# Routing start of a streamed mixture of experts: first groups picked from the unsorted table, shared expert split up, fifth known expert, weight buffers freed in pieces, narrow attention masks

## The chip, the cores and the metric

The kernel runs on one core of a Trainium2 chip. The metric is device microseconds for one execution, first instruction to last output byte. PE below is TensorE (matrix products), DVE is VectorE, ACT is ScalarE, SP is the sync engine, whose queue issues all weight transfers here. One MiB is 1,048,576 bytes.

## What is computed

Two layers over 256 tokens of width 1024. Layer 0 mixes tokens with chunk-causal differential attention, layer 1 with a gated linear recurrence. After each stands a mixture of experts (MoE) and a layer norm:

```python
def route(xf, w_router, bias):
    scores = sigmoid(xf @ w_router)                 # 64 experts in 8 groups
    # top 4 groups by their two best (scores + bias), then top 8 experts in them
    ...
def moe(...):
    idx, w = route(xf, w_router, bias)
    y = routed_experts(xf, idx, w, w_gate_up, w_down) + swiglu(xf, ws_gate_up, ws_down)
```

Every expert has gate/up weights of 1024x512 (2 MiB) and down weights of 256x1024 (1 MiB), all float32. The MoE streams 64 of them per layer, plus one shared expert of the same size that all tokens use.

The attention mask lets a query see the keys of its own 64-token chunk and of earlier ones.

## The kernel before, in words

Everything is float32. A float32 matrix product appears in the trace as two records per matmul. Routing gives every expert a list of up to 64 (or 32) token slots. Experts are handled in *groups*: group 0 is experts 0 and 1, group 1 is experts 2 and 3 (the `FIXED = 4` known experts, whose weights are loaded before routing is done), and then 12 *turns* of five experts each, a turn being a group of three (weight slots 0, 1, 2) and a group of two (slots 3, 4). The five of a turn are looked up in `order`, the list of experts sorted by load, which exists only once routing has been worked out. Gate/up weights of slot 0 live in `stream[:, 0]`, its down weights in `stream[:, 1]`; slots 1 and 2 in `w_gu` and `w_dn`; slots 3 and 4 in `odd`. There is one buffer per slot, so a slot's next weights can be requested only when PE has used the present ones.

Each group goes through: `one_hot` (DVE builds the pick matrix from the slot table), `gather` (PE collects tokens), `turn_pick`, `gate_up` (PE), SiLU and product (ACT, DVE), `turn_hidden`, `down` (PE), `scatter` (PE adds into the PSUM sum). `first_groups` does groups 0 and 1 and prepares turn 0; `step` does one group of a turn; `steps(a, b)` loops over turns. `residual()` adds the scaled input after four turns.

Order at the start of an MoE on PE: transposes of x and router logits, shared expert gate/up for tokens 0 to 127 (L799), `positions` (L818 to L824, prefix sums of the chosen experts), more shared gate/up for tokens 128 to 255 in three portions with `turn_table` (L832) and `sort_table` (L839 to L842) between them, three gathers, `turn_shared` (L810), the fourth gather, then `first_groups`, in which `shared_down` (L861) stands ahead of the first `down` (L771).

SP's queue issues in order and blocks at each wait. In `load_first_turn` it waits for `order_ok`, reads five experts, waits for `sh_ps` (shared gate/up done, which frees slot 0), then for `gu_ps` (a group's gate/up done), `sdn_ps` (shared down done), `gu_ps` again, and `dn_ps` twice. `load_group` does later turns in the same way: three or two gate/up loads behind `gu_ps`, then the down loads behind `dn_ps`.

In attention `scores(h)` makes, for each of two maps of a head, a mask product (L617, 384 columns), a 128-column product (L618) and a 256-column product (L620); the latter two contract over 64 rows, rows 0 to 63 for map 0 and 64 to 127 for map 1.

## Time and profile before

| | |
|---|---|
| time, median of 3 runs | 1365.16 us (1365.01 to 1367.9) |
| the profiled execution's own time | 1364.61 us |
| its span, first to last instruction | 1362.7 us |
| PE busy | 1257.3 us (92%) |
| DVE busy / ACT busy | 290.9 us / 318.4 us |
| weight queue | 454.60 MB, 81.4% of 16 DMA engines' span |
| granted TensorE clock, mean | 0.963 |

The span is what the rows count from. Its difference from the execution's time (1.9 us) lies around it. A busy PE is not PE at its peak, and in the MoE it is busy most of the time while it is also waiting for weights now and then; which of the two sets the end has to be read stage by stage.

### The profile page before, as it was taken

The page shows a single profiled execution, that of the slowest core. Times are in us where ns is not written, and L with a number is a line of the kernel's source. Part 1 is how long each engine was busy: PE and PEld are TensorE (multiplying, and loading weights), DVE is VectorE, ACT ScalarE, POOL GpSimd, SP SyncE. Part 2 cuts the span into 40 slices and gives each one's busy share as a digit, 9 for nine tenths or more (in the row PEclk, how much of TensorE's full clock was granted, in tenths as well). Part 3 has the DMA queues.
Part 4 walks back from the last instruction along what each step waited for, and adds up shares of the span by engine and source line. Part 5 has one row for each costly group of instructions (what it writes and reads, how often), then busy time and mean ns, then how long its engine had stood idle before and what let it go on. Part 6 is the DMA issues. An engine that isn't in the chain of part 4 may idle for free.

```text
span 1362.7 us, 19218 instructions
## 1 busy us (share of the span) xinstructions
PE 1257.3 (92%) x7481; PEld 637.2 (47%) x7482; DVE 290.9 (21%) x662; ACT 318.4 (23%) x753; POOL 0.2 (0%) x4
## 2 busy tenths in 40 slices
PE   8998989999899898889899999999998998889886
PEld 3444454444344444444368654644443444444442
DVE  1223261111101101111215733511111111110113
ACT  1224131222122221122113431312221112222111
POOL 0000000000000000000000000000000000000000
PEclk9998889999899999998999999899999999999998
DMA  7354345999999999999865327569999999999994
GB/s 284 114 230 151 137 176 216 425 423 425 426 424 423 426 428 424 425 425 425 312 262 185 125 95 258 199 252 417 426 426 428 423 424 426 425 423 427 425 422 176
DMA packets 61595, 455.21 MB, mean 334 GB/s; under 512 B 5472, under 2 KB 5872, under 8 KB 28272
## 3 DMA queue, kind: packets, MB, share of 16 engines
q1 hardware_dynamic: 61552, 454.60, 81.4%
q8 instruction: 31, 0.51, 0.2%
q14 instruction: 12, 0.10, 0.0%
HBM read 453.54 MB, written 1.05 MB: 334 GB/s over the span
## 4 chain that ended last, share of the span: by engine, by line
PE 63%; DMA 31%; DVE 3%; ACT 1%; issue 1%; SPq 1%; PEldq 0%; PEld 0%; DVEq 0%
DMA odd<-in_moe_w_gate_up 27%; PE ps L746 21%; PE ps L542 10%; PE ps L771 6%; PE ps L553 4%; PE ps L569 4%; DMA w_gu<-in_moe_w_gate_up 4%; PE ps L715 3%; PE ps L782 3%; PE ps L799 2%; PE ps L873 1%; PE ps L861 1%; PE ps L1057 1%; PE ps L754 1%; SPq L413 1%
## 5 line engine op out<-in xcount | busy, mean ns | idle before, releaser
L1114 ACT ACTIVATE work<-ps 128x512 f32<-128x512 f32 (+3 forms) x252 | 119.7, 477 | 631.3 <-PE ps L746 454.7
L746 PE MATMUL ps<-odd,work 128*64 128x512 f32 x832 | 201.1, 639 | 41.7 <-DMA odd<-in_moe_w_gate_up 41.7
L746 PE MATMUL ps<-stream,work 128*32 128x512 f32 x768 | 174.4, 607 | 15.9 <-DMA w_gu<-in_moe_w_gate_up 13.6
L746 PE MATMUL ps<-w_gu,work 128*32 128x512 f32 (+1 forms) x832 | 188.6, 607 | 0.0
L542 PE MATMUL ps<-stream,xT 128*128 128x512 f32 x320 | 148.1, 615 | 3.5 <-ACT xT L1114 1.9
L746 PEld LDWEIGHTS ps<-odd,work 128*64 128x64 f32 x832 | 68.0, 146 | 161.9 <-issue 161.8
L1771 DVE TENSOR_TENSOR y_lo<-ps,y_hi 128x512 fp32r<-128x512 f32 x104 | 72.0, 692 | 312.0 <-ACT y_hi L1114 312.0
L1766 DVE SCALAR_TENSOR_TENSOR work<-work,small,ps 128x256 f32<-128x256 f32 x52 | 25.0, 481 | 504.6 <-ACT work L1114 469.8
L715 PE MATMUL ps<-pick,x_hi 128*128 128x256 f32 x416 | 113.8, 307 | 0.0
L715 PEld LDWEIGHTS ps<-pick,x_hi 128*128 128x128 f32 x416 | 78.9, 190 | 58.9 <-issue 58.9
L746 PEld LDWEIGHTS ps<-stream,work 128*32 128x32 f32 x768 | 51.3, 112 | 116.2 <-issue 114.3
L715 PE MATMUL ps<-pick,x_lo 128*128 128x256 f32 x416 | 103.3, 282 | 0.0
L771 PE MATMUL ps<-odd,work 128*64 128x512 f32 x416 | 100.3, 604 | 0.9 <-ACT work L1114 0.9
L1114 ACT ACTIVATE y_hi<-ps 128x512 fp32r<-128x512 f32 x104 | 62.2, 598 | 145.5 <-PE ps L771 145.5
L542 PEld LDWEIGHTS ps<-stream,xT 128*128 128x128 f32 x320 | 61.1, 197 | 74.4 <-issue 69.5
L771 PE MATMUL ps<-w_dn,work 128*32 128x512 f32 (+1 forms) x416 | 94.4, 595 | 0.0
L782 PE MATMUL ps<-y_hi,place 128*128 128x512 f32 x208 | 87.6, 421 | 0.6 <-DVE y_lo L1771 0.6
L771 PE MATMUL ps<-stream,work 128*32 128x512 f32 x384 | 87.0, 595 | 0.0
L782 PE MATMUL ps<-y_lo,place 128*128 128x512 f32 x208 | 82.4, 396 | 0.0
L715 PEld LDWEIGHTS ps<-pick,x_lo 128*128 128x128 f32 x416 | 79.1, 190 | 0.5 <-issue 0.5
L782 PEld LDWEIGHTS ps<-y_hi,place 128*128 128x128 f32 x208 | 39.1, 188 | 49.5 <-issue 40.2
L569 PE MATMUL ps<-stream,odd 128*128 128x512 f32 x128 | 58.5, 613 | 1.2 <-issue 0.8
(216 smaller groups left out, 1055.0 us busy)
## 6 DMA issues: line engine op xcount, KB each, us to landing
w_gu<-in_moe_w_gate_up SPq DMA_DIRECT2D x52, 2048.0 KB, 23.2
odd<-in_moe_w_gate_up SPq DMA_DIRECT2D x48, 2048.0 KB, 24.0
w_dn<-in_moe_w_down SPq DMA_DIRECT2D x52, 1024.0 KB, 27.2
odd<-in_moe_w_down SPq DMA_DIRECT2D x48, 1024.0 KB, 22.7
stream<-in_moe_w_gate_up SPq DMA_DIRECT2D x24, 2048.0 KB, 18.6
stream<-in_moe_w_down SPq DMA_DIRECT2D x24, 1024.0 KB, 25.1
stream<-in_hgrn_w_in SPq DMA_DIRECT2D x8, 2048.0 KB, 9.4
stream<-in_attn_w_in SPq DMA_DIRECT2D x5, 2048.0 KB, 8.7
```

What stands on the lines that cost most here:

```text
L413: sp.dma_start(gate_up_of(s), expert_gu(layer, e[s])).then_inc(gu_in[s], 16)
L542: t = pe.matmul(ps[:, unit_bank(n), :], xT[:, j, tt * P:(tt + 1) * P], w[:, j, :], start=(j == 0), stop=(j == J - 1))
L553: t = pe.matmul(ps[:, n % 4, i * SEQ:(i + 1) * SEQ], w[:, j, c:c + P], xT[:, j, :], start=(j == 0), stop=(j == J - 1))
L569: t = pe.matmul(ps[:, tt * HALVES + c, :], oT[:, h, tt * P:(tt + 1) * P], w[:, h, :], start=(h == 0), stop=(h == HEADS - 1))
L715: t = pe.matmul(ps[:, bank, i * 2 * P:(i + 1) * 2 * P].rearrange("p (u c) -> p u c", u=2), half[:, tt, j, :], pick[:, :, tt, :], start=(n ...
L746: t = pe.matmul(ps[a:b, bank, :], xg[:, u, j, a:b], gate_up_of(s)[:, j * BANK:(j + 1) * BANK], start=(j == 0), stop=(j == J - 1))
L771: t = pe.matmul(ps[a:b, 5 + 2 * half, :], hidT[:, u, f, a:b], down_of(s)[:, at:at + BANK], start=(f == 0), stop=(f == FT - 1))
L782: pe.matmul(ps[:, tt * HALVES + half, :], place[:, u, tt * P:(tt + 1) * P], y[:, half, :], start=False, stop=last and y is y_lo, skip_grou ...
L799: t = pe.matmul(ps[:, 5 + 2 * tt, :], xT[:, j, tt * P:(tt + 1) * P], w[:, j * BANK:(j + 1) * BANK], start=(j == 0), stop=(j == J - 1))
L1114: return nc.scalar.activation(out_, in_, func, **kw)
L1766: stt(out=hid[:, u, :], in0=silu[:, u, :], scalar=gate_slot[:, u:u + 1], in1=ps[:, bank, FF:2 * FF], op0=ALU.mult, op1=ALU.mult).then_inc( ...
L1771: tt_op(y_lo[:, half, :], ps[:, 5 + 2 * half, :], y_hi[:, half, :].bitcast(F32), ALU.subtract).then_inc(ylo_ok, 1)
```

## The change

Six edits:

1. Slots for groups 0 and 1 are the experts' own columns, so their one-hots are now built from `table[:, :, 0, :]`, which is not sorted yet, ahead of the sort. Gathers 0 and 1 move ahead of `turn_table` and `sort_table`, and group 0's gate/up is done in quarters between the other gathers.
2. The shared expert is spread: two of its products go into the transposes of x, `shared_gate_up(1, ...)` mostly behind group 1's gate/up, and `shared_down` behind two turns (`SHARED_AT = 2`). The shared down weights are loaded later, into `xT`.
3. A fifth known expert: expert 4 takes slot 0 of turn 0. Its down weights are loaded before routing in the place that held the shared down weights.
4. Slots 1 and 2 are reloaded in quarters (`quarter_ps`), slots 3 and 4 in halves (`half_ps`), as PE is done with each piece.
5. The mask product of attention covers only the 2 x 64 columns that are masked, and the products of the two maps alternate.
6. Constants shrink by 320 columns.

```diff
-                e = [expert_at(FIXED + i) for i in range(TURN)]
+                e = [FIXED] + [expert_at(FIXED + i) for i in range(1, TURN)]
+                def piece(s, i, n):
+                    cols = slice(i * GU // n, (i + 1) * GU // n)
+                    sp.dma_start(gate_up_of(s)[:, cols], expert_gu(layer, e[s])[:, cols]).then_inc(gu_in[s], 16)
+                for i in range(4):
+                    if i < 3:
+                        sp.wait_ge(quarter_ps, 3 * layer + i + 1)
+                    else:
+                        sp.wait_ge(gu_ps, g - 1)
+                    for s in (1, 2):
+                        piece(s, i, 4)
+                for i in range(2):
+                    if i < 1:
+                        sp.wait_ge(half_ps, layer + 1)
+                    else:
+                        sp.wait_ge(gu_ps, g)
+                    for s in (3, 4):
+                        piece(s, i, 2)
                 sp.wait_ge(sh_ps, TT * (layer + 1))
-                sp.dma_start(gate_up_of(0), expert_gu(layer, e[0])).then_inc(gu_in[0], 16)
-                sp.wait_ge(gu_ps, g - 1)
-                for s in (1, 2):
-                    sp.dma_start(gate_up_of(s), expert_gu(layer, e[s])).then_inc(gu_in[s], 16)
-                sp.wait_ge(sdn_ps, layer + 1)
-                sp.dma_start(down_of(0), expert_dn(layer, e[0])).then_inc(dn_in[0], 16)
-                sp.wait_ge(gu_ps, g)
-                for s in (3, 4):
-                    sp.dma_start(gate_up_of(s), expert_gu(layer, e[s])).then_inc(gu_in[s], 16)
+                piece(0, 0, 1)
+                sp.dma_start(sh_down, shared_w_down[layer].rearrange("(p j) n -> p (j n)", j=FT)).then_inc(sdn_in, 16)
                 sp.wait_ge(dn_ps, 2 * g - 2)
...
                 def first_groups():
-                    g, turns = base, turns_of(-1)
-                    gate_up(g, 0, (1, 2), turns, rounds=True)
-                    turn_list()
-                    gate_up(g + 1, 1, (3, 4), turns, bank=7)
+                    gather(g, 0, bank=1)
+                    turn_table()
+                    gather(g, 1, bank=2)
+                    sort_table()
+                    turn_shared(0)
+                    gate_up_quarter(g, 0, gates)
+                    gather(g, 2, bank=7)
+                    gate_up_quarter(g, 1, gates)
+                    gather(g, 3, bank=1)
+                    for q in (2, 3):
+                        gate_up_quarter(g, q, gates)
                     pe.wait_ge(gates_ok, layer + 1)
                     turn_pick(g, 0, ((0, 2), True))
+                    gate_up(g + 1, 1, (3, 4), gates, halves=True, bank=7)
+                    turn_list()
+                    turn_pick(g + 1, 1, ((2, 2), False))
+                    pe.wait_ge(shT_ev, TT * layer + 1)
                     turn_hidden(g, 0)
-                    turn_pick(g + 1, 1, ((2, 2), False))
-                    shared_down()
-                    down(g, 0, 0, (1, 2), turns)
+                    shared_gate_up(1, range(2, J))
+                    down(g, 0, 0, (1, 2), downs)
...
-                steps(0, RESIDUAL_AT)
+                steps(0, SHARED_AT)
+                shared_down()
+                steps(SHARED_AT, RESIDUAL_AT)
                 residual()
```

The scores of a head in attention:

```diff
-                for m in range(2):
-                    pe.matmul(ps[:, b, 0:P + SEQ], ident_r, mask_r, start=True, ...)
-                    pe.matmul(ps[:, b, 0:P], a_qT[rows_m, h, 0:P], a_kT[rows_m, h, 0:P], ...)
-                    t = pe.matmul(ps[:, b, P:P + SEQ], a_qT[rows_m, h, P:SEQ], a_kT[rows_m, h, :], ...)
+                for b in banks:
+                    pe.matmul(masked, ident_r, mask_r, start=True, ...)       # 2 x 64 columns
+                for q, keys, at in ((slice(0, P), slice(0, P), 0), (slice(P, SEQ), slice(0, SEQ), P)):
+                    for m, b in enumerate(banks):
+                        t = pe.matmul(ps[:, b, at:at + keys.stop], a_qT[rows_m, h, q], a_kT[rows_m, h, keys], ...)
```

PE's order from `positions` to `sort_table` in an MoE, before (L818 to L824 are `positions`, L799 the shared gate/up, L832 `turn_table`, L839 to L842 `sort_table`, L715 the first gather):

```order
L818 MATMUL ps<-work,cst 128x64
...
L824 MATMUL ps<-cst,work 128x1 x2
L799 MATMUL ps<-stream,xT 128x512 x3
L832 MATMUL ps<-cst,x 128x128 x2
L799 MATMUL ps<-stream,xT 128x512 x2
L839 MATMUL ps<-x,cst 1x64
L841 MATMUL ps<-x 128x128 x2
L842 MATMUL ps<-x 128x64
L799 MATMUL ps<-stream,xT 128x512 x3
L715 MATMUL ps<-pick,x_hi 128x256
```

The same place after the change (L822 is the shared gate/up, L735 a gather of eight such rows, L868 `turn_table`, L875 to L878 `sort_table`, L846 `turn_shared`, L778 the first quarter of group 0's gate/up):

```order
L860 MATMUL ps<-cst,work 128x1 x2
L822 MATMUL ps<-stream,xT 128x512
L735 MATMUL ps<-pick,x_hi 128x256
...
L868 MATMUL ps<-cst,x 128x128 x2
L735 MATMUL ps<-pick,x_hi 128x256
...
L875 MATMUL ps<-x,cst 1x64
L877 MATMUL ps<-x 128x128 x2
L878 MATMUL ps<-x 128x64
L846 MATMUL ps<-cst,work 128x128 x2
L778 MATMUL ps<-w_gu,work 64x512 x4
```

Seven of the eight second-half shared products have left the stretch around the sort, and gathers and the first quarter have come in.

PE between group 1's gate/up and the first `down`, before (L746 gate/up, L850 the overflow list, L725 and L727 `turn_pick`, L754 `turn_hidden`, L861 shared down, L771 down):

```order
L746 MATMUL ps<-odd,work 64x512 x16
L725 MATMUL ps<-cst,pick 128x128 x2
L727 MATMUL ps<-work,pick 128x2 x2
L754 MATMUL ps<-cst,work 128x128 x2
L725 MATMUL ps<-cst,pick 128x128 x2
L727 MATMUL ps<-work,pick 128x2 x2
L861 MATMUL ps<-stream,work 128x512 x8
L771 MATMUL ps<-w_dn,work 64x512 x8
```

After (L763 is group 1's gate/up, L886 the overflow list, L785 `turn_hidden`, L802 down):

```order
L745 MATMUL ps<-cst,pick 128x128 x2
L747 MATMUL ps<-work,pick 128x2 x2
L763 MATMUL ps<-odd,work 64x512 x16
L886 MATMUL ps<-cst,small 1x32 x2
L745 MATMUL ps<-cst,pick 128x128 x2
L747 MATMUL ps<-work,pick 128x2 x2
L785 MATMUL ps<-cst,work 128x128 x2
L822 MATMUL ps<-stream,xT 128x512 x6
L802 MATMUL ps<-w_dn,work 64x512 x8
```

Eight shared down products left this place, and six shared gate/up products came into it.

SP's queue behind the reading of `order`, before (L390 to L398 are the issues of the diff):

```order
L390 ISA [waits sh_ps]
L390 DMA stream<-in_moe_w_gate_up 128x4096
L393 ISA [waits gu_ps]
L393 DMA w_gu<-in_moe_w_gate_up 128x4096
L393 ISA
L393 DMA w_gu<-in_moe_w_gate_up 128x4096
L395 ISA [waits sdn_ps]
L395 DMA stream<-in_moe_w_down 128x2048
```

After, the first pieces (L398 is `piece`; four reads of `order` stand ahead instead of five):

```order
L398 ISA [waits quarter_ps]
L398 DMA w_gu<-in_moe_w_gate_up 128x1024
L398 ISA
L398 DMA w_gu<-in_moe_w_gate_up 128x1024
L398 ISA [waits quarter_ps]
L398 DMA w_gu<-in_moe_w_gate_up 128x1024
```

And the end of them:

```order
L398 DMA odd<-in_moe_w_gate_up 128x2048
L398 DMA stream<-in_moe_w_gate_up 128x4096 [waits sh_ps]
L416 DMA xT<-in_shared_w_down 128x2048
L419 ISA [waits dn_ps]
L419 DMA w_dn<-in_moe_w_down 128x2048
```

Slot 0 and the shared down weights now stand behind all pieces, ahead of the waits for `dn_ps`.

## Rows read from the trace of the kernel before

**Rows 1.** The page: span, and 40 slices of PE clock and DMA rate.

```profile
span 1362.7 us, 19218 instructions
PEclk9998889999899999998999999899999999999998
GB/s 284 114 230 151 137 176 216 425 423 425 426 424 423 426 428 424 425 425 425 312 262 185 125 95 258 199 252 417 426 426 428 423 424 426 425 423 427 425 422 176
```

**Rows 2.** Chain that ended last: start us, us, what.

```profile
249.00 7.00 PE ps L746 x64
...
281.06 7.07 PE ps L746 x64
...
387.02 7.96 PE ps L873 x16
...
486.94 27.37 DMA odd<-in_moe_w_gate_up
...
523.93 27.37 DMA odd<-in_moe_w_gate_up
```

**Rows 3.** Timeline of SP's issues, both MoEs: start us, us, issue.

```profile
203.24 0.35 SPq L390 DMA_DIRECT2D stream<-in_moe_w_gate_up  x1
214.93 0.85 SPq L393 DMA_DIRECT2D w_gu<-in_moe_w_gate_up  x2
...
233.88 0.33 SPq L395 DMA_DIRECT2D stream<-in_moe_w_down  x1
...
246.96 0.86 SPq L404 DMA_DIRECT2D odd<-in_moe_w_down  x2
256.22 0.34 SPq L413 DMA_DIRECT2D stream<-in_moe_w_gate_up  x1
...
931.03 0.33 SPq L413 DMA_DIRECT2D stream<-in_moe_w_gate_up  x1
```

**Rows 4.** Windows: us, busy of PE, PEld, DVE, ACT, POOL, PEclk, DMA, GB/s.

```profile
184.00:188.00 4.00, 4.00 (x7) 1.69 (x6) 3.66 (x27) 0.77 (x1) 0.00 (x0) 0.55 0.67 226
...
228.00:232.00 4.00, 4.00 (x10) 1.81 (x9) 0.00 (x0) 0.00 (x0) 0.00 (x0) 0.93 0.00 0
```

**Rows 5.** Timeline of the second MoE's start, PE and DVE.

```profile
868.67 0.33 PE L818 MATMUL ps<-work,cst 128*128 128x64 f32 x2
870.32 0.29 DVE L1679 SCALAR_TENSOR_TENSOR x<-ps,work 128x128 f32<-128x128 f32 x1 [3.60 <-PE ps L824]
876.48 0.75 DVE L1757 TENSOR_TENSOR pick<-cst,work 128x256 fp32r<-128x256 f32 x2
882.80 0.48 PE L810 MATMUL ps<-cst,work 128*128 128x128 f32 x2 [0.81 <-ACT work L1114]
900.48 0.50 PE L754 MATMUL ps<-cst,work 128*128 128x128 f32 x2 [1.30 <-DVE work L1766]
901.40 7.11 PE L861 MATMUL ps<-stream,work 128*128 128x512 f32 x16
923.74 0.62 PE L746 MATMUL ps<-stream,work 128*32 128x512 f32 x2
```

**Rows 6.** Timeline of the first MoE's start.

```profile
182.95 9.38 PE L799 MATMUL ps<-stream,xT 128*128 128x512 f32 x16
189.28 0.29 DVE L1677 TENSOR_TENSOR x<-work 128x128 f32<-128x128 f32 x1
192.16 0.33 PE L818 MATMUL ps<-work,cst 128*128 128x64 f32 x2
...
248.93 0.62 PE L746 MATMUL ps<-stream,work 128*32 128x512 f32 x2
```

**Rows 7.** Timeline of one head's scores, and of a recurrence level.

```profile
50.81 0.45 PE L617 MATMUL ps<-y_hi 128*128 128x384 f32 x1
51.19 0.49 PE L618 MATMUL ps<-odd 64*128 64x128 f32 x2
53.26 0.44 PE L617 MATMUL ps<-y_hi 128*128 128x384 f32 x1
...
774.66 1.43 PE L1057 MATMUL ps<-odd 128*32 128x32 f32 x128
```

More of the change, by code:

```diff
@@ L35 @@
 FIXED = 4
+KNOWN = FIXED + 1
 TURN = 5
@@ L117, with arrived @@
 HGRN_COLUMNS = [2048, 1024, 1536, 0, 512, 2560, 3072, 3584]
+SHARED_BANK = [5, 3]
 TURN_BANK = [4, 5, 4, 5, 0, 1, 2, 3]
+def arrived(k):
+    return 16 * sum(ITEMS[i][0] != "dn0" for i in range(k % 2, k + 1, 2))
 def unit_bank(n):
@@ L730, in turn_pick, with gate_up @@
                 t.then_inc(xg_ps, 1)
-            def gate_up(g, u, slots, turns, rounds=False, last=False, bank=5):
-                if not rounds:
-                    pe.wait_ge(xg_ev, 3 * g + (4, 1)[u])
+            def gate_up(g, u, slots, turns, halves=False, last=False, bank=5):
+                pe.wait_ge(xg_ev, 3 * g + (4, 1)[u])
                 for s in slots:
@@ L773, in down, with scatter @@
                 t.then_inc(dn_ps, 1)
-            def scatter(g, u, half, last=False):
+            def scatter(g, u, half, first=False, last=False):
                 pe.wait_ge(ylo_ok, 2 * g + half + 1)
@@ L782, in scatter, with shared_gate_up @@
                         pe.matmul(ps[:, tt * HALVES + half, :], place[:, u, tt * P:(tt + 1) * P], y[:, half, :],
-                                  start=False, stop=last and y is y_lo, skip_group_check=True)
+                                  start=first and y is y_hi, stop=last and y is y_lo, skip_group_check=True)
             def experts(layer):
+                def shared_gate_up(tt, js):
+                    w = item("sgu", layer, 0)
+                    for j in js:
+                        t = pe.matmul(ps[:, SHARED_BANK[tt], :], xT[:, j, tt * P:(tt + 1) * P], w[:, j * BANK:(j + 1) * BANK],
+                                      start=(j == 0), stop=(j == J - 1))
+                    if js[-1] == J - 1:
+                        t.then_inc(sh_ps, 1)
                 pe.wait_ge(router_in, 16 * (layer + 1))
@@ L895, in first_groups @@
+                    down(g, 0, 0, (1, 2), downs)
                     pe.wait_ge(hid_ok, g + 2)
-                    down(g, 0, 1, (1, 2), turns)
+                    down(g, 0, 1, (1, 2), downs)
+                    turn_shared(1)
                     gather(g + 2, 0)
+                    pe.wait_ge(ovf_ok, layer + 1)
                     for half in range(HALVES):
-                        scatter(g, 0, half)
+                        scatter(g, 0, half, first=True)
+                    pe.wait_ge(shT_ev, TT * (layer + 1))
@@ L902, in first_groups @@
                     for half in range(HALVES):
-                        down(g + 1, 1, half, (3, 4), turns)
+                        down(g + 1, 1, half, (3, 4), downs)
                         gather(g + 2, 2 + half)
@@ L921, in step @@
                         turn_pick(g + 1, 1, ((it * TURN + (FIXED + 3), 2), False))
-                    down(g, u, 0, slots, turns)
+                    down(g, u, 0, slots, downs)
                     if ahead:
                         gather(g + 1, 2)
-                    down(g, u, 1, slots, turns, last)
+                    down(g, u, 1, slots, downs, last)
                     if ahead:
```

191 lines of the change are left out of this document (97 added, 94 removed).

## The prediction

> **What bounds the kernel now.** I read the page first. Its row of DMA rates shows two long plateaus of about 425 GB/s, one per MoE, and lower rates before each [rows 1]. The reader is to see that inside a plateau no faster PE can help, and outside it the weight stream is not what limits. The chain says the same at a finer grain. Late in the MoE two waits for gate/up weights start 523.93 - 486.94 = 36.99 us apart, which is one turn of five experts, 15 MiB: 15.73 MB / 36.99 us = 425 GB/s. Early in the MoE the chain runs through PE, and a turn takes 281.06 - 249.00 = 32.06 us [rows 2]. So PE is the slower one only at the start, and from then on the stream falls further behind PE with every turn, by 4.9 us. The end of an MoE is therefore the moment from which the stream never stops, plus a fixed number of bytes.
>
> When is that moment? I took the issues of SP. After 233.88 nine MiB are asked for, the last two at 246.96; at 425 GB/s nine MiB take 22.2 us, so they are through at 256.1 (counting from the issue, since the lag from issue to first byte is the same for all). The first load of turn 1 is asked at 256.22 [rows 3]. So the stream has just run dry when PE finishes the first gate/up of turn 0, and from there it is never dry again. The same load stands at 931.03 in the second MoE [rows 3]. Before that point there are holes: 0 GB/s in 228 to 232 [rows 4]. **The quantity to predict is how much earlier PE ends that first gate/up, provided that its weights are there.** I call p the start of `positions` and s the start of that gate/up. In the second MoE s - p = 923.74 - 868.67 = 55.07 us [rows 5], in the first 248.93 - 192.16 = 56.77 [rows 6]. The rest of the time, attention and recurrence, is a chain of dependent work, mainly PE's.
>
> **The change part by part.**
>
> *Between p and s.* `shared_down` leaves: 7.05 us from its start to the next product (7.11 with the last record's tail) [rows 5]. One of the eight shared products of the second half moves ahead of p: 16 records take 7.05, so two take 0.88. PE waits 1.30 before `turn_hidden` and 0.81 before the second `turn_shared` [rows 5]; both waits are for ACT or DVE to turn something round, and the new order puts a 7 us gate/up or 5 us of shared products into those places, so I count both at nothing. A new wait comes: gather 0 needs the one-hots. DVE starts on the positions' result 1.65 us after p (870.32), needs 0.29 for the table and 0.75 for two one-hots [rows 5], with a semaphore 2.8; PE has work until 1.5 + 0.88 = 2.4. New wait 0.4 to 0.6, take 0.5. Later gathers, quarters and the sort interleave: `sort_table` needs the table turned and copied, which a gather of some 1 us covers; if that cover were gone it would cost that 1 us. Sum 7.05 + 0.88 + 1.30 + 0.81 - 0.5 = **9.5 us**, so s = p + 45.5 in the second MoE.
>
> In the first MoE s - p is 1.70 longer. That is the half clock level met under `shared_down`: the clock is 0.93 in 228 to 232 already back from it [rows 4]. Its cause, a wait just ahead, is removed; but a half-level spell may fall elsewhere. I count 1.0 of 1.70: **10.5 us**.
>
> *Before p.* Two shared products go between the transposes and the logits. In the first MoE they run partly at the half level, 0.55 in 184 to 188 [rows 4]; two of them there take up to 3.4 us while PE would idle only some 1.1 and 0.1 us. So logits, and with them DVE's routing, come about 1.5 later. Against it p is now bound by PE: DVE had its choice at 189.28 - 0.03 and PE reached `positions` at 192.16, held by 16 shared records from 182.95 [rows 6]. Now 14 stand there. From 1.5 later, 14 records instead of 16: at the half level 0.2 lost, with the full level regained earlier (16 records at it take 7.05 instead of 9.2) up to 1.5 gained. I take 0.5 gained per MoE: **1.0**, bounds -1 and +3 together.
>
> *Are the weights there?* The new order in p-time, with a gather about 1 us and a quarter 7.05 / 4 = 1.8: gather 0 at 2.8, sort done at 6.4, four quarters with two gathers between them to 15.9, group 1's gate/up to 23.6, small products and six shared ones (5.3) to 30, two downs (3.6) to 33.5, and then the 11.7 us to s that stand in the rows too (901.40 + 7.05 + 3.6 = 912.0 to 923.74 [rows 5]): 45.5 again, with 0.3 for `turn_shared`. SP: first pieces can be asked about p + 9.5 (before it was 203.24 - 192.16 = 11.1 [rows 3]; one read of `order` less and the sort about 1 us earlier). The last quarter is free at p + 15.9, the halves at p + 20.1 and 23.6, `sh_ps` at p + 30, the first `dn_ps` at p + 33.5, the second at p + 43.5 (two before s, as 246.96 is before 248.93). With 2.47 us per MiB the stream ends pieces at p + 30, slot 0 and shared down at 37.6, two downs at 42.5, the last two at 48.4. Gate/up 0 of turn 0 starts at 45.5 with slot 0 present since 35. The next load is asked at s + 7.3 = p + 52.8 (256.22 - 248.93). **So weights are early by 4.4 us, and PE decides; a stall moves from PE to the stream, where it costs nothing.** Quarters against whole loads are worth nothing then: without them the stream would still end before p + 52.8. The fifth known expert only moves 1 MiB and spares one read; its down weights take the place that shared down had, and the bytes are the same. Nothing.
>
> *`shared_down` behind two turns* costs 7.05 on PE, `residual` 7.96 [rows 2] as before. Turn n's loads are asked at s + 7.3 + 32.06n plus these, the stream is busy until s + 7.3 + 36.99n. Behind `shared_down` the margin is 2 x 4.93 - 7.05 = 2.8 us, behind the residual 4 x 4.93 - 15.0 = 4.7. Covered; without cover it is up to 7.05 per MoE.
>
> *Attention.* PE is the chain there. A head's scores take 53.26 - 50.81 = 2.45 us, and from a mask product to the next product 51.19 - 50.81 = 0.38 [rows 7]. Of 384 columns (0.16 at the full level) the new one has 128, and two stand together, which removes one of two changes between 128-row and 64-row products (0.2 each side by the same rows: 0.38 less the 0.16). Lower bound: 128 columns of this type are not in any row; if they cost as much as 384, only the change is saved, 0.2 per head, 1.6 in all. Upper: the six heavy products of two maps overlap, as small tiles do in the recurrence, 128 records in 1.43 us [rows 7]; then about half of the 1.7 us goes too, 1.3 per head, 10.4 in all. I take the mask's part and a little overlap, 0.6: **4.8 us**, nearer the score rows, which are the same products.
>
> The scores rows show 64-row products one after another, about 0.16 us each [rows 7]. The Trainium skill's TensorEngine Tiling (Array Packing), Key Properties, says that tiles on different rows can load weights and multiply in parallel and that changing the tiling mode drains the engine. By it the alternation alone would halve the 1.7 us, and the sum would be 10.4 instead of 4.8 here. No row has two row groups side by side, so it stays a rival.
>
> *Constants* lose 0.16 MB: below 0.4 us of the stream while PE waits for its first weights; nothing to 0.4. I take nothing.
>
> **Sum:** 9.5 + 10.5 + 1.0 + 4.8 = 25.8. The profiled execution took 1364.6 (span 1362.7), the median of the runs is 1365.2, 0.6 above it. 1365.2 - 25.8 = **1339.4**, say 1339.
>
> **The rivals.**
>
> *A, row groups overlap fully:* 5.6 more, 1334. For it the tiny tiles of the recurrence, against it nothing but the absence of a row. 15%.
>
> *B, shared work comes back as a hole in the stream:* the margin of 2.8 us is thin, and half-level spells occur in the turns. If it is eaten and all of 7.05 comes through in both MoEs: 1339 + 14 = 1353; if half of it, 1346. 8%.
>
> *C, the clock:* 16 records took 9.38 in one MoE's start where they take 7.1 at the full level [rows 5, 6]. Such a loss of 2.3 once or twice per MoE in the new stretch: 1344 to 1348. 8%.
>
> *D, it was the stream after all:* if turn 0's weights came at a pace that PE cannot outrun, only attention is gained: 1360. Against it the empty window [rows 4]. 4%.
>
> *E, slower than before:* small pieces move slowly. Eight MiB now go as 512 KiB and 1 MiB transfers. If they take T from p + 9.5, the stream is done at p + 26.8 + T. Over 26 us (323 GB/s) it starts to cost, and at 39.4 us (213 GB/s) all gain is gone (the load was asked at p + 64.1 and 62.4 before, mean 63.2; plus 2.9 per MoE from attention and p, less 26.8). At a third of the plateau's rate T is 59 us, 20 per MoE beyond that: 1365 + 39 = 1404. Against it: the row of 226 GB/s in 184 to 188 is a queue that ran out, and the plateau's last slices, where the last group comes in 1 MiB and 512 KiB transfers, are still 425 and 422 [rows 1]. 5%.
>
> The Trainium skill's DMA: Bandwidth & Descriptors, section Bandwidth, advises at least 1 MiB per transfer for 75% of the peak. By it the pieces would run near 320 GB/s, just where E begins to cost, so less than 1 us per MoE. It gives E its chance, not its price.
>
> **Chances.** Forecast 60%, within 1339 +- 4; A 15, B 8, C 8, D 4, E 5. 1329 to 1352 holds the forecast, A, C and most of B. 0.2% of the time is 2.7 us, about what a measurement can tell from no change. Faster than that: all but E and half of D, 93%; within 2%; slower 5%.
>
> **What would show it.** Right: PE's first gate/up of turn 0 (L763) begins 45 to 46 us after `positions` in both MoEs; the load behind it is issued 7.3 later, with the stream empty for 3 to 5 us ahead of it and never again; that load is issued some 16 us earlier than before in the first and 26 in the second MoE; the scores of a head take 1.8 to 1.9 us. Wrong: a hole in the plateau near turn 3 (B), PE idle at the first slot's weights (D, E), heads' scores at 1.2 us (A).

## The result, and the profile after

The changed kernel takes 1323.62 us, the median of 4 runs (1321.42 to 1327.12), against 1365.09 us (1362.08 to 1367.9) for the kernel before on the same chip: a ratio of 0.9711, with a 95% interval of 0.9676 to 0.9747. That is 41 us faster; 26 were forecast, and the range ended at 1329. The profiled execution took 1323.38 us with a span of 1321.6; the lines below belong to it. A second measurement gave 1322.2 us and 0.9705 (0.9668 to 0.9743).

The page after, for [rows 1]: span, TensorE clock in tenths, and GB/s, 40 slices each.

```profile
span 1321.6 us, 19306 instructions
PEclk9999999999999989999899999999999999899998
GB/s 283 129 255 131 265 193 361 423 427 425 424 424 425 425 427 425 423 426 423 304 237 129 129 121 280 228 368 423 427 425 422 424 428 425 425 424 423 429 421 170
```

The two plateaus stand at the same rate and without a gap, so the weight stream is no faster. The clock row has fewer 8s than before, above all in the first third.

The start of turn 0 is where the prediction looked. PE's timeline (start us, us, instruction, idle time ahead of it) in the first and the second mixture of experts, for [rows 5, 6]:

```profile
174.33 0.43 PE L854 MATMUL ps<-work,cst 128*128 128x64 f32 x2 [1.36 <-DVE work L1740]
...
177.32 0.36 PE L735 MATMUL ps<-pick,x_hi 128*128 128x256 f32 x1 [0.30 <-DVE pick L1700]
...
220.51 0.62 PE L763 MATMUL ps<-stream,work 128*32 128x512 f32 x2
...
836.53 0.43 PE L854 MATMUL ps<-work,cst 128*128 128x64 f32 x2 [0.72 <-DVE work L1740]
```

From `positions` to turn 0's first gate/up (p and s below, as in the prediction) it is 220.51 - 174.33 = 46.18 us in the first (56.77 before), and 46.18 in the second (55.07 before). SP's issues behind it, for [rows 3]:

```profile
218.11 0.85 SPq L422 DMA_DIRECT2D odd<-in_moe_w_down  x2
227.79 0.34 SPq L431 DMA_DIRECT2D stream<-in_moe_w_gate_up  x1
...
880.33 0.86 SPq L422 DMA_DIRECT2D odd<-in_moe_w_down  x2
890.01 0.34 SPq L431 DMA_DIRECT2D stream<-in_moe_w_gate_up  x1
```

The first load of turn 1 goes out 7.28 us after s, and 28.4 and 41.0 us earlier than before. The layer norm behind each mixture begins 27.8 us earlier (647.69 against 675.50) and 41.1 us (1309.75 against 1350.88). So the end of a mixture did follow this load, and by the predicted rule. The stream is empty just ahead of it and then full (windows, columns as in [rows 4]):

```profile
224.00:228.00 4.00, 4.00 (x38) 1.33 (x31) 0.00 (x0) 0.35 (x1) 0.00 (x0) 1.00 0.55 221
228.00:232.00 4.00, 3.88 (x32) 2.02 (x34) 0.48 (x1) 1.15 (x6) 0.00 (x0) 1.00 0.83 258
232.00:236.00 4.00, 4.00 (x28) 1.55 (x22) 2.12 (x5) 1.07 (x2) 0.00 (x0) 1.00 1.01 434
```

**Where the 41.1 us of the span came from**, each stretch before less after:

- attention, to the start of the last output-projection product: 170.5 - 154.5 = 16.0;
- from there to `positions`: 21.7 - 19.9 = 1.8 in the first mixture, 20.1 - 16.7 = 3.4 in the second;
- from `positions` to the last scatter product: 482.7 - 472.7 = 10.0 and 481.7 - 472.7 = 9.0;
- the recurrent layer: 173.7 - 172.8 = 0.9.

The MoE term is where it was put. The surprise is attention, 16.0 where 4.8 stood, and the way to `positions`, 5.2 where 1.0 stood. The chain in attention shows the first part of it (start us, us, what); a head is one L636 piece and the L640 piece behind it, for [rows 7]:

```profile
49.37 0.41 PE ps L636 x2
49.78 0.86 PE ps L640 x8
50.63 0.37 PE ps L636 x2
51.00 0.86 PE ps L640 x8
51.86 7.06 PE ps L560 x16
```

A head takes 1.23 us instead of 2.45: the number of rival A in the prediction. Eight heads are 9.8 us. The other 6.2 us lie in stretches where TensorE ran at its lower clock level. Two pieces of the chain, the same records at two levels, show 3.6 of them (1.5 and 2.1); the rest is in the pieces beside them. Before:

```profile
109.53 8.54 PE ps L542 x16
...
138.98 5.59 PE ps L569 x8
```

and after:

```profile
100.28 7.06 PE ps L560 x16
...
125.09 3.44 PE ps L587 x8
```

Sixteen records of 128x512 take 7.06 us at the full level (2.4 GHz), and 8.54 where a part of them runs at half of it. In attention the kernel before had two such stretches in this profile, 6.8 us each, and the changed one none.

On the way to `positions` it is the clock as well. PE's timeline, the last router logits of the first mixture, before:

```profile
179.50 3.65 PE L791 MATMUL ps<-w_router,xT 128*128 128x64 f32 x16 [1.12 <-DVE xT L1462]
```

and after:

```profile
164.94 1.97 PE L834 MATMUL ps<-w_router,xT 128*128 128x64 f32 x16
```

The same sixteen records take half the time. In the second mixture it is 3.64 and 1.97 us. `positions`, which stood behind shared products before, now waits for the routing on DVE (1.36 us in the timeline above).

### The profile page after: what moved, and what is told of

Same layout as the page of the kernel before. It is cut to its first block, busy times and chain, and to the rows that moved or that the text cites. A ratio compares the mean times of both kernels' runs of the same rounds, so it can differ in the third digit from the quotient of the medians.

```text
span 1321.6 us, 19306 instructions
## 1 busy us (share of the span) xinstructions
PE 1230.3 (93%) x7481; PEld 624.6 (47%) x7482; DVE 290.9 (22%) x662; ACT 317.3 (24%) x753; POOL 0.2 (0%) x4
## 4 chain that ended last, share of the span: by engine, by line
PE 68%; DMA 25%; DVE 3%; ACT 2%; issue 1%; SPq 1%; PEldq 0%; PEld 0%; DVEq 0%
PE ps L763 21%; DMA odd<-in_moe_w_gate_up 13%; DMA w_gu<-in_moe_w_gate_up 12%; PE ps L560 10%; PE ps L802 8%; PE ps L735 5%; PE ps L571 4%; PE ps L813 4%; PE ps L587 4%; PE ps L907 1%; PE ps L778 1%; PE ps L896 1%; PE ps L822 1%; PE ps L545 1%; PE ps L785 1%
## 5 line engine op out<-in xcount | busy, mean ns | idle before, releaser
L1161 ACT ACTIVATE work<-ps 128x256 f32<-128x256 f32 (+3 forms) x252 | 119.7, 476 | 622.1 <-PE ps L763 438.0
L763 PE MATMUL ps<-odd,work 128*64 128x512 f32 x832 | 189.7, 609 | 26.0 <-DMA odd<-in_moe_w_gate_up 26.0
L763 PE MATMUL ps<-stream,work 128*32 128x512 f32 x768 | 179.6, 622 | 20.8 <-DMA w_gu<-in_moe_w_gate_up 18.3
L763 PE MATMUL ps<-w_gu,work 128*32 128x512 f32 x768 | 179.6, 623 | 0.0
L763 PEld LDWEIGHTS ps<-odd,work 128*64 128x64 f32 x832 | 64.1, 140 | 138.5 <-issue 138.4
L735 PE MATMUL ps<-pick,x_hi 128*128 128x256 f32 x416 | 113.7, 306 | 0.6 <-DVE pick L1700 0.6
L763 PEld LDWEIGHTS ps<-stream,work 128*32 128x32 f32 x768 | 52.4, 114 | 126.4 <-issue 122.5
L735 PEld LDWEIGHTS ps<-pick,x_hi 128*128 128x128 f32 x416 | 78.9, 190 | 62.2 <-issue 62.2
L735 PE MATMUL ps<-pick,x_lo 128*128 128x256 f32 x416 | 103.5, 282 | 0.0
L802 PE MATMUL ps<-odd,work 128*64 128x512 f32 x416 | 100.3, 604 | 0.9 <-ACT work L1161 0.9
L802 PE MATMUL ps<-w_dn,work 128*32 128x512 f32 (+1 forms) x416 | 94.4, 595 | 0.0
L802 PE MATMUL ps<-stream,work 128*32 128x512 f32 x384 | 87.0, 593 | 2.2 <-issue 0.2
L735 PEld LDWEIGHTS ps<-pick,x_lo 128*128 128x128 f32 x416 | 79.0, 190 | 0.0
```

The lines of the kernel that those rows point to most:

```text
L735: t = pe.matmul(ps[:, bank, i * 2 * P:(i + 1) * 2 * P].rearrange("p (u c) -> p u c", u=2), half[:, tt, j, :], pick[:, :, tt, :], start=(n ...
L763: t = pe.matmul(ps[a:b, bank, :], xg[:, u, j, a:b], gate_up_of(s)[:, j * BANK:(j + 1) * BANK], start=(j == 0), stop=(j == J - 1))
L802: t = pe.matmul(ps[a:b, 5 + 2 * half, :], hidT[:, u, f, a:b], down_of(s)[:, at:at + BANK], start=(f == 0), stop=(f == FT - 1))
L1161: return nc.scalar.activation(out_, in_, func, **kw)
```

## The experiments

### Scores

The changed kernel with the maps one after the other:

```diff
-for q, keys, at in (...):
-    for m, b in enumerate(banks):
+for m, b in enumerate(banks):
+    for q, keys, at in (...):
```

> The changed kernel, with the score products of a head's two maps issued one map after the other again; the narrow masks stay. My first theory: in the changed kernel the products of the two maps overlap, because they use different halves of TensorE's rows, and that overlap is most of why a head's scores fell from 2.45 to 1.23 us. Then this kernel's scores cost 1.9 to 2.0 us a head (the mask's saving alone stays), eight heads give back 5 to 6 us, and the time is 1328 to 1330 us, the ratio to the kernel before 0.975. The rival: the narrow masks and the smaller products alone explain the 1.23 us, and the order of issue matters to nothing: 1323 to 1324 us, ratio 0.971, scores still 1.2 to 1.3 us a head.

Measured 1320.63 us, ratio 0.9694 (0.9642 to 0.9745). Its chain:

```profile
49.64 0.86 PE ps L640 x8
50.50 0.37 PE ps L636 x2
50.87 0.86 PE ps L640 x8
```

The rival's number. The order of the products has no part in it, but that does not say that nothing overlaps. The next kernel takes both maps from the same rows, which leaves the second map's scores out.

```diff
-rows_m = slice(m * SUB, (m + 1) * SUB)
+rows_m = slice(0, SUB)
```

> The changed kernel, with the score products of both maps taken from the same 64 rows (rows 0 to 63); this leaves the second map out of the computation and puts the first one in its place, with as many products of the same shapes. In the run that issued the maps one after the other a head's eight records took 0.86 us as well, so the order is not what matters. Theory: products of different row halves run side by side in any order, as long as no 128-row product stands between them; 768 columns of two passes in 0.86 us are half of what the 384 columns of one map took before (0.85 us). Then on the same rows nothing overlaps: the eight records take about 1.5 us a head (twice 0.64, and 0.2 for the change of shape), attention is 5 us longer, the time 1328 us, ratio 0.975. Rival: no overlap, and what cost the time before was a product of 128 rows between the maps; then the eight records still take 0.86 us, and the time is 1323 us, ratio 0.971.

Measured 1328.84 us, 0.9746 (0.9723 to 0.9768). The chain:

```profile
50.21 1.50 PE ps L640 x8
51.72 0.48 PE ps L636 x2
52.20 2.86 PE ps L640 x8
```

The same eight records take 1.50 us at the full level (the second 2.86 is at the half one). So products on the two row halves do run side by side, in either order. In the kernel before, where each map's mask (128 rows) stood between the two maps, they took 0.85 us a map, one after the other. The kernel with the same rows also brought lower clock into attention (about 52, 106 and 137 us), so the last output-projection product starts at 168.4 us, 13.9 later, of which the products are 8 x 0.64 = 5.1; this profiled run was the slowest of its four.

The mask's width alone, on the changed kernel:

```diff
-mask_r = y_hi[:, 0, 0:2 * CHUNK]...
+mask_r = y_hi[:, 0, 0:P + SEQ]
```

> The changed kernel with the wide masks again: each map's mask product covers 384 columns instead of 128; the maps' products still stand together. With the narrow masks a pair of masks takes 0.37 us where it follows products of 64 rows, as one wide mask alone did before (0.38 us). Theory: 256 columns more by two maps cost 0.2 us a head, so a head's scores take 1.45 us, eight heads 1.7 us: 1325 us, ratio 0.9725. Rival: the masks' columns are covered by something else, or change the clock in attention: no change in time, or 5 us and more.

Measured 1322.84 us, 0.9705 (0.9669 to 0.9741). From its chain:

```profile
49.04 0.86 PE ps L643 x8
49.90 0.55 PE ps L639 x2
50.44 0.86 PE ps L643 x8
```

A pair of masks takes 0.55 instead of 0.37 us: 0.18 per head, 1.4 us for eight, which the whole time does not resolve. The maps overlap here too, with masks as wide as before, so what had kept them apart was the place of the second mask, between them. Of the 1.22 us that a head gained, the narrow columns are 0.18, and the rest, 1.04, comes from putting the maps next to one another: 1.50 - 0.86 = 0.64 of overlap, and by subtraction 0.4 for one change between 128-row and 64-row products in each direction, which no run shows by itself.

The new scores on the kernel before, and the changed kernel with the old scores:

> The kernel before, with only the new scores (narrow masks, the two maps in turn); the mixture of experts is as before. Theory: attention gains 16 us in all, of which 10 us are the scores themselves (8 heads by 1.2 us) and 6 us are two stretches at the lower clock level, at 105 and 136 us of the kernel before, that vanish because TensorE has other idle times now. Then the time is 1349 us (ratio 0.988). Rival one: the lower clock has another cause (the chip's, or the order in the first mixture of experts), and only the scores gain: 1355 us, ratio 0.993. Rival two: part of the attention's gain is lost again in the clock ahead of the routing: 1353 to 1358 us.

> The changed kernel with attention's scores and masks as they were before; the mixture of experts stays changed. Theory: the stretches at the lower clock in attention go with the scores, because the scores' own length decides how TensorE's work and waits alternate there; then both come back (near 105 and 136 us), attention ends at 169 to 171 us instead of 154.5, and the time is 1336 to 1338 us, ratio 0.980. Rival: those stretches are chance of one execution, and only the score products' 9.8 us come back: 1333 us, ratio 0.977. The sum of the parts run so far says 1337 us: the new scores alone gave 0.9898 of the kernel before.

Measured 1350.9 us, 0.9898 (0.9849 to 0.9946), and 1336.43 us, 0.9801 (0.9764 to 0.9839). By the ratios the new scores alone gain 13.9 us and all the other edits 27.1, together 41.0; the whole change gained 39.5 by its ratio, so the parts add up within the intervals. With the old scores on the changed kernel the last output-projection product starts at 170.3 us, as before (170.5).

With the new scores on the kernel before it starts at 157.4 us, 13.1 earlier and not 16. The first of the two stretches at the lower clock is gone, but there is one of 6.8 us from 123.1 (a window of that run):

```profile
124.00:132.00 8.00, 7.67 (x18) 4.18 (x19) 0.00 (x0) 1.37 (x7) 0.00 (x0) 0.63 0.00 0
```

It falls behind the same waits of PE for ACT as the one at 136 us did. So of the 16.0 us in attention, 9.8 come from the scores themselves, and of the 6.2 of the clock a part depends on the execution.

### The clock

Does the lower clock belong to the kernel, or to one execution? Both kernels once more:

> The kernel before once more, for a second profile. If the stretches belong to the kernel, two of them stand in attention (near 105 and 136 us), and 10 us of the lower clock ahead of each routing, with 20 to 22 us from the last out-projection product to the positions; if they are chance, the profile shows them elsewhere. The time is 1358 to 1369 us, ratio 1.000.

> The changed kernel once more, for a second profile of the same program. If the stretches at the lower clock belong to the kernel, it shows none or one short one in attention, at most one ahead of the first routing and none ahead of the second, and one at 650 us; the last out-projection product starts at 154 to 158 us, and the positions follow 18 to 20 us and 16.6 us after it in the two mixtures. If they are chance, they stand elsewhere, also in attention. The time is 1321 to 1326 us either way, ratio 0.971.

Measured 1364.27 us, ratio 1.0011 (0.9982 to 1.004), and 1322.2 us, 0.9705. Windows over the same two places, first of the kernel before:

```profile
104.00:112.00 8.00, 8.00 (x19) 4.22 (x19) 3.87 (x12) 3.99 (x17) 0.00 (x0) 0.58 0.73 272
136.00:144.00 8.00, 7.03 (x14) 3.75 (x15) 0.46 (x2) 1.81 (x7) 0.00 (x0) 0.57 0.00 0
```

then of the changed one:

```profile
104.00:112.00 8.00, 8.00 (x30) 3.96 (x29) 3.68 (x11) 2.70 (x10) 0.00 (x0) 1.00 0.03 8
136.00:144.00 8.00, 7.66 (x25) 3.79 (x24) 0.50 (x1) 1.26 (x2) 0.00 (x0) 1.00 0.27 63
```

The lower clock of the kernel before starts at 105.3 and 136.0 us in this profile, at 105.6 and 136.4 in the first, and at 105.5 and 136.2 in the changed kernel with the old scores. In each of the five profiles whose scores are slow, the kernel with the same rows among them (106.4 and 137.2 us), both stretches are there. In the twelve whose scores are quick the first never is. The second is there in six, at 123 to 125 us, for 6.8 us in four and 3.4 in two, and absent in six, with the same code in attention. So the first goes with the length of the scores, and the second with the execution too: the four with 6.8 us are those where TensorE reached its full level latest at the start, 13.9 to 14.2 us. Why is open, and no run here changed that start: TensorE waits 6.4 us between 60 and 170 us before, and 6.3 us in attention after.

Ahead of the routing, the two shared products, put among the transposes of the kernel before, or taken from there in the changed one and put back into the row of eight ahead of `positions`:

```diff
 turn_x(2 * layer + 1, tt)
+if tt == 1:
+    shared_gate_up(0, range(1, 2))
 ...
+if tt == 0:
+    shared_gate_up(0, range(0, 1))
```

> The kernel before, with only two of the shared expert's products moved up among the transposes and the logits ahead of the routing. Theory: TensorE's stretches at the lower clock ahead of the routing (177.2 to 187.5 us and 853.0 to 863.2 us of the kernel before) shrink or vanish since TensorE idles less there, and each mixture of experts gains 1.7 to 3.4 us: 1358 to 1362 us, ratio 0.9965. The prediction's own view is the rival: 1 us in both together, 1364 us, ratio 0.999. A second rival: the products stand in front of the second logits and delay them by their 0.5 us each: 1365 to 1366 us.

> The changed kernel, with these two products of the shared expert put back behind the gathers, as a part of the row of eight that leads the first turn. Theory: the stretches at the lower clock ahead of the routing come back, 1.7 to 3.4 us in each mixture of experts, and the two products lengthen the work between the positions and the first turn by 0.5 us: 1327 to 1331 us, ratio 0.975. Rival: the clock there has nothing to do with these two products, and only their own time returns, 0.5 us by two: 1324 to 1325 us, ratio 0.972.

Measured 1360.75 us, 0.9988 (0.9959 to 1.0017), not told apart from no change, and 1327.92 us, 0.9743 (0.9694 to 0.9792). From the last output-projection product to `positions` it is 18.2 and 16.7 us in the one, 21.9 and 20.8 in the other; before it was 21.7 and 20.1. So on the kernel before the products are worth 3.5 us on that way in each mixture. Over all the profiles: a stretch of 10.2 us at the lower clock stands ahead of the second routing in all four without the early products, and in one of the thirteen with them (3.4 us); ahead of the first it is four of four (6.8 to 10.2 us) against four of thirteen (3.4 to 6.8).

In the kernel before, a part is given back behind: the lower clock now falls at 188.5 us, and `positions` to turn 0 is 58.5 and 56.9 us instead of 56.8 and 55.1 (56.8 in both in the second profile of the kernel before). From `positions` to the last scatter 2.2 us more are taken in each mixture than in the first profile of the kernel before, so that 2.5 of the 6.9 us are left; the medians differ by 2.5, which the interval does not tell from nothing.

Is it that TensorE is busy, or that fewer products stand behind the logits? The products done twice, first for nothing:

```diff
-shared_gate_up(0, range(2, J))
+shared_gate_up(0, range(J))
```

> The changed kernel, with the two products of the shared expert done twice: early, among the transposes, where their result is thrown away, and again in their old place in the row of eight. Putting them back alone brought back stretches at the lower clock (163.1 us for 6.8 us, 825.3 us for 10.2 us) and made the time from the last out-projection product to the positions 21.9 and 20.8 us instead of 19.8 and 16.6. Theory: what keeps the clock up is that TensorE is busy there, whatever with. Then this kernel takes 17 to 20 us over that way in each mixture of experts, and 1324 to 1325 us in all, ratio 0.972. Rival: what helps is that the row of eight is shorter behind the logits; then it takes 21 to 22 us like the kernel with the products back, and 1328 us or more, ratio 0.975.

Measured 1324.42 us, 0.9721 (0.9698 to 0.9744). Windows ahead of the second routing, without the early products (the kernel with them put back):

```profile
824.00:830.00 6.00, 4.69 (x27) 4.13 (x27) 4.87 (x5) 3.45 (x3) 0.00 (x0) 0.61 0.95 403
830.00:836.00 6.00, 6.00 (x19) 4.21 (x19) 4.63 (x23) 3.74 (x4) 0.00 (x0) 0.54 1.01 412
```

and with them done for nothing:

```profile
820.00:826.00 6.00, 4.89 (x30) 3.41 (x29) 4.46 (x8) 3.17 (x3) 0.00 (x0) 1.00 0.64 208
826.00:832.00 6.00, 5.37 (x31) 3.83 (x31) 4.71 (x4) 4.77 (x5) 0.00 (x0) 1.00 0.97 397
```

The way is 18.6 and 17.5 us, though sixteen shared records stand behind the logits again: work that is thrown away keeps the clock up there. The Trainium skill's TensorE: Matmul & The Clock Gate, Part 1, ties the clock to how busy the array has been; here the rows agree, in attention they leave it open.

Filler wherever TensorE waits for a layer norm or a copy:

```diff
+def fill(n, bank=7):
+    for _ in range(n):
+        pe.transpose(ps[:, bank, 384:512], ident, ident)
```

> The changed kernel, with transposes of the identity put in as filler where TensorE waits for the layer norm and for the copies of its transposes: 32 and three times 6 behind the first mixture of experts, 8 and 6 behind each attention-like part ahead of the routing; nothing uses their result. Theory: the lower clock follows TensorE's idle time there, so the stretches at 160.4 us (3.4 us) and 651.9 us (6.8 us) vanish, and what was at half speed there, 1.7 and 2 to 3 us of it on the chain, is gained: 1319 to 1320 us, ratio 0.968. Rival: the filler stands in the way of the transposes (at 0.13 us each, up to 1 us at each place) and the clock falls elsewhere instead: 1324 to 1326 us, ratio 0.972.

Measured 1323.51 us, 0.9717 (0.9697 to 0.9736): no gain. Yet the clock did what was expected. Windows behind the first mixture, of the changed kernel:

```profile
648.00:656.00 8.00, 2.71 (x9) 2.07 (x10) 7.31 (x14) 1.32 (x3) 0.00 (x0) 0.75 0.68 237
656.00:664.00 8.00, 8.00 (x17) 3.33 (x16) 0.89 (x1) 0.00 (x0) 0.00 (x0) 0.83 1.00 422
```

and with the filler:

```profile
648.00:656.00 8.00, 6.91 (x26) 3.96 (x27) 4.79 (x8) 1.12 (x2) 0.00 (x0) 1.00 0.95 387
656.00:664.00 8.00, 7.82 (x29) 4.24 (x28) 0.69 (x1) 1.08 (x2) 0.00 (x0) 1.00 1.00 407
```

PE got ahead and then waited for the projection's weights (PE's timeline with the filler):

```profile
668.46 11.71 PE L579 MATMUL ps<-xT,stream 128*128 128x256 f32 x53 [1.59 <-DMA stream<-in_hgrn_w_in]
```

From the first mixture's last scatter to the recurrent layer's last output projection it is 173.8 us, and 172.8 and 173.9 in the two profiles without the filler. A better clock is worth only what the stream leaves PE to gain.

### The mixture of experts

`shared_down` ahead of turn 0, and whole loads instead of quarters and halves:

```diff
-steps(0, SHARED_AT)
 shared_down()
-steps(SHARED_AT, RESIDUAL_AT)
+steps(0, RESIDUAL_AT)
```

```diff
-for i in range(4):
-    if i < 3:
-        sp.wait_ge(quarter_ps, 3 * layer + i + 1)
-    ...
+sp.wait_ge(gu_ps, g - 1)
+for s in (1, 2):
+    piece(s, 0, 1)
+...
```

> The changed kernel with shared_down right ahead of the turns instead of behind the second. Its 16 products take 7.0 us of TensorE in front of turn 0. Theory, as in the prediction's terms: the load of turn 1 is issued when turn 0's first group has read its weights, so it is issued 7 us later in both mixtures of experts and the stream's empty stretch grows by that: 14 us in all, 1337 us, ratio 0.981. Rival: the stretch ahead of turn 0 is long enough to hide part of it, because turn 0's own weights are then waited for: 1330 us or less.

> The changed kernel with the first groups' weights replaced in whole loads again, behind the last product that reads them, instead of in quarters and halves. The quarters let a replacing load start up to three quarters of a row of 16 products earlier. The prediction has nothing for the pieces by themselves. In the changed kernel the stream moved 372 to 388 GB/s while they ran, against 420 to 430 on the plateau. Theory: what counts is when turn 0's weights are there, and they come 14 to 20 us ahead of their use, so the pieces buy nothing on the path but fill the stream earlier: between 0 and 2 us a mixture, 1325 us, ratio 0.972. Rival: without the pieces the stream runs dry ahead of turn 0 and every byte not moved there is paid at the plateau's end, 3 us a mixture: 1330 us, ratio 0.976.

The first took 1340.72 us, 0.9817 (0.9785 to 0.9849), 17 more than the changed kernel by the medians and 14.5 by the ratios; 14 were expected. `positions` to turn 0 is 54.4 and 53.2 us, 8.2 and 7.0 more (the first with a stretch of lower clock at 178.1 us), and `positions` to the last scatter 479.3 and 479.7, 6.6 and 7.0 more. The stream stood still meanwhile:

```profile
228.00:232.00 4.00, 4.00 (x26) 1.33 (x28) 0.00 (x0) 0.00 (x0) 0.00 (x0) 1.00 0.17 68
232.00:236.00 4.00, 4.00 (x44) 1.24 (x40) 0.00 (x0) 0.00 (x0) 0.00 (x0) 1.00 0.00 0
```

Its profile is 18.1 us longer than the changed kernel's: 13.6 are these, 3.2 lie in attention, where it has a stretch of lower clock at 123.5 us, 3.0 in the recurrent layer, and 1.7 were gained ahead of the first routing. The second took 1322.75 us, 0.9683 (0.9651 to 0.9715): the pieces are worth nothing that these runs resolve. Whole, the loads begin later and end later (one window there, then one at turn 0):

```profile
188.00:192.00 4.00, 4.00 (x22) 1.61 (x20) 0.00 (x0) 0.75 (x3) 0.00 (x0) 1.00 0.00 0
...
224.00:228.00 4.00, 4.00 (x38) 1.32 (x31) 0.00 (x0) 0.38 (x1) 0.00 (x0) 1.00 1.00 406
```

but turn 0 still starts 46.2 us after `positions` in both mixtures. In pieces the stream had 372 to 388 GB/s between 188 and 200 us.

Last, a version meant to be faster: turn 0's first group frees its weights in halves, `SHARED_AT` goes to 3 and `RESIDUAL_AT` to 6; alone, and with the filler.

```diff
+sp.wait_ge(half0_ps, layer + 1)
+for s in slots:
+    sp.dma_start(gate_up_of(s)[:, 0:GU // 2], expert_gu(layer, e[s])[:, 0:GU // 2]).then_inc(early_in[s], 16)
 sp.wait_ge(gu_ps, g - 1)
```

> The changed kernel, with the first turn's first group handing its gate/up weights back in halves, so that the load of turn 1 begins after half a group, and with shared_down and the residual two turns later each. In the changed kernel the stream is empty just ahead of that load (0.55 of the queues' time at 224 to 228 us, 0.37 at 888 to 892 us) and full from there on. Theory: the plateau begins half a group, 3.4 us, earlier in both mixtures, and since the stream is the bound up to their ends, all of it is gained: 1317 us, ratio 0.966. Rival one: TensorE's groups become the bound somewhere behind, or the smaller pieces fill the hole with less than the rate, and 1 to 3 us are left: 1321 us, ratio 0.969. Rival two: the turns stall at the second half's semaphore and nothing is gained: 1324 us.

> The two changes tried on the changed kernel together: turn 0's first group in halves, with shared_down and the residual two turns or so later, and the filler transposes at TensorE's waits. Apart they gave ratios of 0.9691 and 0.9717, where the changed kernel had 0.9711. Theory: the halves are worth 1 to 1.5 us in each mixture of experts, less than the 3.4 that the earlier issue is worth at the plateau's rate, and the filler keeps the clock up where the profiled run of it showed so (34 us of the lower level against 54): together 1319 us, ratio 0.967. Rival: the filler only moves the lower clock to other places, and the halves' gain is within the runs' spread: 1321 to 1324 us, ratio 0.970.

Measured 1321.52 us, 0.9691 (0.967 to 0.9712), and 1318.17 us, 0.966 (0.9631 to 0.9689). The hole is filled (window of the first):

```profile
224.00:228.00 4.00, 4.00 (x44) 1.17 (x36) 0.00 (x0) 0.00 (x0) 0.00 (x0) 1.00 0.96 377
```

The bytes moved from 224 to 232 us are 4 us x (377 + 373 - 221 - 258) = 1.08 MB more, 2.6 us of the plateau; the 12 us ahead moved 0.2 MB less, 0.5 us. Of the expected 3.4 us, about 2 were there to be had. To the last scatter the second mixture took 470.2 and 469.8 us instead of 472.7 (471.2 in the second profile), the first 472.4, where a stretch of lower clock fell at 177.8. The pair has the lowest median of all, 4.0 and 5.5 us under the changed kernel's two, but its interval reaches into theirs. The later places of `shared_down` and the residual were not tried without the halves.

## Why the prediction was wrong

**Right:** what bounds the kernel, and the rule for it. s - p came to 46.2 us in both (45 to 46 said), 10.6 and 8.9 less than before (10.5 and 9.5 said), where the second profile of the kernel before has 56.8 us in both and so 10.6 twice; the load behind it 7.3 later; the end of the mixture moved with that load (27.8 for 28.4 us, 41.1 for 41.0); the waits of 1.30 and 0.81 us are gone, and the new one for the one-hots is 0.30 (0.5 said). The kernel with `shared_down` in front confirms the step by its reverse, 7 us for 7 us in each mixture. The other 2 to 3 us of this term, and the fifth known expert, were read from the rows and tried in no run of their own.

**Right, also by run:** the pieces are worth nothing; rival E's slow transfers did not come, and neither did rival B's hole behind `shared_down` (it runs at 284.61 us for 7.11, and the page's rates stay at 421 or more up to the last slice). "Early by 4.4 us" is near: in 224 to 232 the stream lacks 4 us x (204 + 167) GB/s, 3.5 us at 425.

**Wrong, the attention term.** The scores were sized at 0.6 us a head, with "a little overlap", and gained 1.22: 9.8 us for 4.8. The argument was that no row had two row groups side by side, so the nearest row was taken, and in that row the products had a 128-row mask between the maps. Moving that mask away from between the maps was the edit, so the nearest row was the one that the edit made invalid. The "about 0.16 us each" was a misreading besides: eight records in 1.7 us are 0.21. Rival A had the number for the scores, 1.2 us, and its time, 1334, would still have been too high. The Trainium skill's TensorEngine Tiling (Array Packing), Key Properties, says both that tiles on different rows work in parallel and that a change of mode drains the engine; the run on the same rows agrees with the first (1.50 against 0.86 us), and the old order, where the mask was that change, fits the second (0.85 us a map, one after the other).

**Wrong, the clock.** The prediction let it take time back (rival C) or give 1.0 us of 1.70. In attention it had no clock term at all, and 6.2 us went there: two stretches, of which the first left with the slow scores in every profile and the second in half of them. For the term "before p" it had 1.0, with an upper bound of 3, and 5.2 were measured (6.9 in the second profile of the changed kernel). Its reasoning counted the two early products as work that is slow at the half level and delays the logits by 1.5 us. It did not ask whether TensorE would still be at that level with the wait ahead filled: the logits took 1.97 us instead of 3.65, and ended 0.2 and 1.9 us earlier after the output projection, not later. That the whole of 6.2 us fell into the profiled run is in part luck of the execution. Both kinds were visible before: 0.55 in 184 to 188 [rows 4], and the 8s at 105 and 136 us in the clock row [rows 1].

The sum by measured terms, 9.8 + 6.2 in attention, 5.2 before p and 19.5 by s - p, is 40.7 of the span's 41.1 us. The list above has 19.0 for the mixtures and 0.9 for the recurrent layer in place of the 19.5.

## What to carry to other kernels

When an edit takes away the very instruction that separates two others, the old duration of these two is no price for the new ones: look for what that instruction forced (here a change of row shape), and make the case in which it no longer does the likeliest. Read the granted clock under every stretch whose length you carry over, and ask for each half-level stretch whether the edit fills the wait ahead of it; if it does, up to half of that stretch belongs in the sum. Take a second profile before you call such a stretch the kernel's own: here one place had it in every profile, and another in half of them. And a gain on an engine counts up to the next transfer that it catches up with, as the filler showed.

## What the runs showed of the hardware

- Two 64-row products on different row halves run side by side in either order of issue: eight records in 0.86 us, on the same half in 1.50. With a 128-row product between the halves they took 0.85 a half, one after the other.
- In two executions of the kernel before the places of lower clock are nearly the same up to 515 us (105.6 and 105.3, 136.4 and 136.0, 177.3 and 177.0 us) and differ singly behind. In two of the changed kernel neither has one in attention or ahead of the second routing; one has one at 160.4 us that the other lacks. Six of the twelve profiles with quick scores have one in attention, at 123 to 125 us.
- So a kernel's time moves with its mean clock: 44 runs of the kernel before, beside the experiments, reach from 1352.39 us at 0.976 to 1369.02 at 0.962.
- Transfers of 512 KiB and 1 MiB, mixed, moved 372 to 388 GB/s, where the plateau has 425.
- What sets the clock in attention stays open: with equal waits in total (6.4 and 6.3 us), slow scores have two lower stretches in all five profiles, and quick ones one or none.
